# Turning x once by the sum of its halves, with weight splits and transposes moved, in a decoder layer on eight cores

### What does this kernel compute?

```python
xn = rmsnorm(h, g_mix)
proj = xn @ w_in                     # q, k, v, u
q, k = rope(q), rope(k)
o = attend(q, k, v, lam)             # softmax(q1 k1) - lam * softmax(q2 k2), times v
o = rmsnorm(o, g_sub) * (1 - lam_init)
pool_out = pool_mixer(u, ...)
h = h + concat([o, pool_out]) @ w_out
gate, up = split(rmsnorm(h, g_ffn) @ w_gate_up)      # D_FF = 5632
h = h + (silu(gate) * up) @ w_down
h = h + sigmoid(rmsnorm(h, g_ple) @ w_ple_gate) * (p @ w_ple_proj)
y = rmsnorm(h, g_final)
```

### Which lines change?

In words: the load of each quarter of x is made in two halves; x's two halves are added on VectorE (`x_whole`), turned once, and split again out of PSUM into high (ScalarE) and low (VectorE, now a subtraction). Splits of value chunks stand at other places among the evictions. Slots 16 and 17 lie elsewhere and are loaded first at `VP0 + 14` and `VP0 + 16`, not `VP0 + 34` and `VP0 + 35`; the third split buffer is used from `GU0 + 1` on, not `VP0 + 5`. The second norm's matmul stands behind the second output chunk, h's turns one chunk earlier, y is stored in two parts.

```diff
-FIRST_LOADS = {28: 9, 29: 14, VP0 + 5: 10, VP0 + 8: 3, VP0 + 10: 7, VP0 + 11: 8, VP0 + 12: 4, VP0 + 15: 5, VP0 + 16: 6,
-               VP0 + 18: 11, VP0 + 20: 12, VP0 + 22: 13, VP0 + 34: 16, VP0 + 35: 17}
+FIRST_LOADS = {28: 9, 29: 14, VP0 + 5: 10, VP0 + 8: 3, VP0 + 10: 4, VP0 + 11: 7, VP0 + 12: 8, VP0 + 14: 16, VP0 + 16: 17,
+               VP0 + 17: 5, VP0 + 18: 6, VP0 + 20: 11, VP0 + 22: 12, VP0 + 24: 13}
-TURNED_READ = {3: 4, 4: 8, 5: KD, 6: KD}
+TURNED_READ = {3: 4, 4: 8, 16: 12, 17: KD, 5: KD, 6: KD}
-SPLIT_SWITCH = VP0 + 5
+SPLIT_SWITCH = GU0 + 1
...
+        whole = [tmp[:, i * SEQ:(i + 1) * SEQ] for i in range(2)]
...
-                    elif slot in (16, 17) and before is None:
-                        chunk_used(sync, GU0 - 1)
...
-                        sync.dma_start(raws[slot], x_t[c]).then_inc(raw_landed[slot], 16)
+                        sync.dma_start(raws[slot][:, 0:XP // 2], x_t[c][:, 0:XP // 2]).then_inc(x_begun[c], 16)
+                        sync.dma_start(raws[slot][:, XP // 2:XP], x_t[c][:, XP // 2:XP]).then_inc(raw_landed[slot], 16)
...
                 def turn_rows(dt):
-                    for bank, x in ((4, xh3), (5, xl3)):
...
-                        for n in range(4):
-                            ins = turn(ps[:, bank, n * P:(n + 1) * P], x[:, dt, n * P:(n + 1) * P].bitcast(F32), P)
-                        ins.then_inc(S["nat_turned"], 1)
+                    pe.wait_ge(S["x_whole"], dt + 1)
...
+                    for n in range(4):
+                        ins = turn(ps[:, 4 + dt % 2, n * P:(n + 1) * P], whole[dt % 2][:, n * P:(n + 1) * P], P)
+                    ins.then_inc(S["nat_turned"], 1)
...
-                        if i == 0 and n == 0:
+                        if i == 0 and n == 1:
                             o_sums(1)
-                        if i == 1 and n >= 2:
-                            h_turns(n - 2)
+                        if i == 1 and n >= 1:
+                            h_turns(n - 1)
...
-                    nc.scalar.activation(xh3[:, g, 0:SEQ], ps[:, 4, :], ACT.Copy).then_inc(S["nat_high"], 1)
+                    nc.scalar.activation(xh3[:, g, 0:SEQ], ps[:, 4 + g % 2, :], ACT.Copy).then_inc(S["nat_high"], 1)
...
+                def x_whole(g):
...
+                    tt(whole[g % 2], xh3[:, g, 0:SEQ].bitcast(F32), xl3[:, g, 0:SEQ].bitcast(F32), ALU.add).then_inc(S["x_whole"], 1)
...
-                    nc.vector.tensor_copy(xl3[:, g, 0:SEQ], ps[:, 5, :]).then_inc(S["nat_low"], 1)
+                    dve.wait_ge(S["nat_high"], g + 1)
+                    tt(xl3[:, g, 0:SEQ], ps[:, 4 + g % 2, :], xh3[:, g, 0:SEQ].bitcast(F32), ALU.subtract).then_inc(S["nat_low"], 1)
...
-                    if g % 4 in (1, 2):
-                        high_to(value_chunk(g) + 1, g % 4)
+                    if g % 4 == 0:
+                        high_to(value_chunk(g) + 1)
...
-                for n in range(4):
-                    sync.wait_ge(S[("y_even", "y_odd")[n % 2]], n // 2 + 1)
+                for n in range(2):
+                    sync.wait_ge(S["y_even"], n + 1)
+                    sync.wait_ge(S["y_odd"], n + 1)
```

More of the change, by code:

```diff
@@ L255, in layer @@
         S = {n: ctx.enter_context(nc.semaphore(n)) for n in names}
+        x_begun = [ctx.enter_context(nc.semaphore(f"x_begun{i}")) for i in range(PIECES)]
         raw_landed = [ctx.enter_context(nc.semaphore(f"raw_landed{i}")) for i in range(RAW_ALL)]
@@ L270, in layer @@
             xl = sb("x_low", [P, KD * T], F32R, where=front)
-        raw_b = sb("raw_late", [P, 2 * CH])
-        wh_b = sb("w_high2", [P, CH], F32R)
-        wl_b = sb("w_low2", [P, CH], F32R)
+        raw_b = sb("raw_late", [P, 4 * CH])
         sb("pad", [P, KD * T - 4 * CH])
@@ L289, in layer @@
             pl = sb("p_low_sb", [P, 2, R], F32R, where=front)
+            sb("under_w", [P, LEAD - Q4 - 4 * R - 16], where=front)
+            wh_b = sb("w_high2", [P, CH], F32R, where=front)
+            wl_b = sb("w_low2", [P, CH], F32R, where=front)
         raw_d = sb("raw_own", [P, LEAD + 4 * CH])
@@ L316, in layer @@
             + [raw_h[:, i * CH:(i + 1) * CH] for i in range(3)] \
-            + [qu[:, :], wt[:, :]] + [raw_d[:, LEAD + i * CH:LEAD + (i + 1) * CH] for i in range(2)] \
+            + [qu[:, :], wt[:, :]] + [raw_b[:, i * CH:(i + 1) * CH] for i in range(2, 4)] \
             + [keys[:, i * XP:(i + 1) * XP] for i in range(2)]
@@ L480, in _ @@
                         half, src = (XP, CH)[r] // 2, (x_t, weights)[r][0]
-                        sync.dma_start(raws[slot][:, 0:half], src[:, 0:half]).then_inc(S[("x_begun", "w_begun")[r]], 16)
+                        sync.dma_start(raws[slot][:, 0:half], src[:, 0:half]).then_inc((x_begun[0], S["w_begun"])[r], 16)
                     elif kind == "x":
-                        sync.dma_start(raws[slot], x_t[c]).then_inc(raw_landed[slot], 16)
+                        sync.dma_start(raws[slot][:, 0:XP // 2], x_t[c][:, 0:XP // 2]).then_inc(x_begun[c], 16)
+                        sync.dma_start(raws[slot][:, XP // 2:XP], x_t[c][:, XP // 2:XP]).then_inc(raw_landed[slot], 16)
                     else:
@@ L490, in _ @@
                         sync.dma_start(dst, src).then_inc(raw_landed[slot], 16)
-                for n in range(4):
-                    sync.wait_ge(S[("y_even", "y_odd")[n % 2]], n // 2 + 1)
-                    sync.dma_start(y_out[:, n * Q4:(n + 1) * Q4], h[:, n * Q4:(n + 1) * Q4]).then_inc(S["y_stored"], 16)
-                sync.wait_ge(S["y_stored"], 16 * 4)
+                for n in range(2):
+                    sync.wait_ge(S["y_even"], n + 1)
+                    sync.wait_ge(S["y_odd"], n + 1)
+                    q = slice(2 * n * Q4, 2 * (n + 1) * Q4)
+                    sync.dma_start(y_out[:, q], h[:, q]).then_inc(S["y_stored"], 16)
+                sync.wait_ge(S["y_stored"], 16 * 2)
                 sync.wait_ge(S["out_done"], 16 * (4 + SWEEPS))
@@ L651, in sample_turns @@
                     pe.wait_ge(S["sample_scaled"], 1)
-                    pe.wait_ge(S["nat_low"], SAMPLE_MIX + 3)
+                    pe.wait_ge(S["nat_low"], SAMPLE_MIX + 2)
                     for n in range(NPG):
@@ L657, in turn_rows @@
                 def turn_rows(dt):
-                    for bank, x in ((4, xh3), (5, xl3)):
[L660 to L667, removed]
-                        for n in range(4):
-                            ins = turn(ps[:, bank, n * P:(n + 1) * P], x[:, dt, n * P:(n + 1) * P].bitcast(F32), P)
-                        ins.then_inc(S["nat_turned"], 1)
+                    pe.wait_ge(S["x_whole"], dt + 1)
+                    if dt >= 2:
+                        pe.wait_ge(S["nat_low"], dt - 1)
+                    elif dt == 0:
+                        pe.wait_ge(S["h_pooled"], 3)
+                    else:
+                        pe.wait_ge(S["prob_low"], NH)
+                    if dt == SAMPLE_MIX + 3:
+                        pe.wait_ge(S["sample_paired"], 2)
+                    for n in range(4):
+                        ins = turn(ps[:, 4 + dt % 2, n * P:(n + 1) * P], whole[dt % 2][:, n * P:(n + 1) * P], P)
+                    ins.then_inc(S["nat_turned"], 1)
                 def mix_rows(dt):
@@ L719, in sample_values @@
                     pe.wait_ge(S["sample_paired"], 2)
-                    pe.wait_ge(S["nat_high"], KD)
+                    pe.wait_ge(S["nat_low"], KD)
                     for i in range(NH):
@@ L781, in _ @@
                         prob_turns(i + 1)
-                turn_rows(0)
+                    if i == 6:
+                        turn_rows(0)
                 turn_rows(1)
@@ L850, in _ @@
                         rows_chunk(GU0 + 8 * j + i, by_slice(hh), by_slice(hl), 4 * (i % 4), GATE_BANKS[j % 3][i // 4], R, i % 4 == 0, i % 4 == 3)
-                        if j == 0 and i < 2:
-                            h_turns(2 + i)
+                        if j == 0 and i == 0:
+                            h_turns(3)
                         if j and i == 1:
@@ L904, in high_half @@
                     elif c == SPLIT_SWITCH:
-                        act.wait_ge(S["xw_ready"], KD)
+                        chunk_used(act, GU0 - 1)
                     nc.scalar.activation(whs[split_slot(c)][:, q], raws[raw_slot(r)][:, q], ACT.Copy).then_inc(S["w_high"], 1)
@@ L921, in x_high @@
                         k = 4 * p + i
-                        if k < 2:
-                            act.wait_ge(S["x_begun"], 16)
+                        if i < 2:
+                            act.wait_ge(x_begun[p], 16)
                         else:
@@ L944, in _ @@
                 x_high(3)
+                x_square(2)
                 high_to(2)
-                x_square(2)
                 high_to(3)
@@ L1110, in _ @@
                 nat_high(0)
+                high_to(VP0)
                 nat_high(1)
+                high_to(VP0 + 1)
                 xw_high(0)
@@ L1132, in _ @@
                 o_scale(0)
+                high_to(WA0)
```

(81 more changed lines are left out.)

7 lines of the change are left out of this document (3 added, 4 removed).

### What did one profiled run look like?

The page is one execution under the profiler, slowest core; times in us unless marked ns, Lnnn a source line. Parts: engine busy times, 40 slices in busy tenths (PEclk is TensorE's granted clock), DMA queues, the critical chain, the costliest instruction groups (busy, mean ns, idle before and its releaser), DMA issues.

```text
span 792.9 us, 10045 instructions; the slowest of 8 cores (787.0 to 792.9 us)
## 1 busy us (share of the span) xinstructions
PE 736.0 (93%) x3813; PEld 499.7 (63%) x3813; DVE 610.9 (77%) x706; ACT 492.0 (62%) x606; POOL 27.0 (3%) x32
## 2 busy tenths in 40 slices
PE   3979999899999999899999999999999898989994
PEld 3947878688588888455555555555555454545552
DVE  4689677755946658989888988888787778777895
ACT  5766434443533347687777777776666676566874
POOL 1101110000400000000000000000000000000000
PEclk9999999999999999999999999999999999999998
DMA  8984735648863629999999999999999999999991
GB/s 254 329 283 176 252 98 178 214 153 283 251 217 113 212 87 268 300 337 346 342 341 333 344 347 338 336 342 346 343 331 337 347 342 340 324 348 345 344 330 37
DMA packets 35331, 221.77 MB, mean 280 GB/s; under 512 B 3790, under 2 KB 4060, under 8 KB 10448
## 3 DMA queue, kind: packets, MB, share of 16 engines
q1 hardware_dynamic: 33044, 212.79, 79.7%
q0 software_dynamic: 2240, 8.35, 3.4%
HBM read 219.65 MB, written 1.47 MB: 279 GB/s over the span
## 4 chain that ended last, share of the span: by engine, by line
PE 48%; DMA 33%; DVE 13%; ACT 3%; issue 2%; SPq 1%; ACTq 0%; DVEq 0%
DMA raw_own<-in_weights 16%; PE banks L502 10%; PE banks L504 9%; PE banks L503 9%; PE banks L520 6%; DVE w_low L408 6%; PE banks L684 6%; DMA raw_probs<-in_weights 5%; DMA wide<-in_weights 4%; DMA raw<-in_weights 4%; DMA products<-in_weights 3%; ACT w_high L906 2%; PE banks L541 2%; PE banks L708 2%; PE banks L646 1%
## 5 line engine op out<-in xcount | busy, mean ns | idle before, releaser
L502 PE MATMUL banks<-w_high,activations 128*66 128x512 f32 x592 | 235.5, 398 | 19.4 <-DVE w_low L408 15.3
L503 PE MATMUL banks<-w_low,activations 128*66 128x512 f32 x592 | 233.3, 394 | 0.0
L504 PE MATMUL banks<-w_high,activations 128*66 128x512 f32 x592 | 233.1, 394 | 0.0
L408 DVE TENSOR_TENSOR w_low<-raw,w_high 128x1024 fp32r<-128x1024 f32 x120 | 141.2, 1220 | 25.8 <-ACT w_high L906 25.3
L906 ACT ACTIVATE w_high<-raw 128x1024 fp32r<-128x1024 f32 x120 | 121.2, 1052 | 36.8 <-PE banks L520 17.0
L502 PEld LDWEIGHTS banks<-w_high,activations 128*66 128x66 f32 x592 | 80.8, 137 | 85.6 <-issue 18.3
L504 PEld LDWEIGHTS banks<-w_high,activations 128*66 128x66 f32 x592 | 81.0, 137 | 56.6 <-issue 0.6
L408 DVE TENSOR_TENSOR w_low<-raw_own,w_high 128x1024 fp32r<-128x1024 f32 x84 | 98.5, 1220 | 19.7 <-ACT w_high L906 19.5
L503 PEld LDWEIGHTS banks<-w_low,activations 128*66 128x66 f32 x592 | 81.1, 137 | 51.4 <-issue 0.4
L906 ACT ACTIVATE w_high<-raw_own 128x1024 fp32r<-128x1024 f32 x84 | 85.5, 1055 | 26.0 <-DMA raw_own<-in_weights 19.0
L502 PE MATMUL banks<-w_high,x_high_own 128*66 128x512 f32 (+1 forms) x128 | 52.3, 408 | 11.6 <-DVE w_low L408 11.6
(11 more groups left out here) (243 smaller groups left out, 1020.4 us busy)
## 6 DMA issues: line engine op xcount, KB each, us to landing
raw<-in_weights SPq DMA_DIRECT2D x59, 1024.0 KB, 23.1
raw_own<-in_weights SPq DMA_DIRECT2D x42, 1024.0 KB, 32.8
raw_late<-in_weights SPq DMA_DIRECT2D x23, 1024.0 KB, 32.9
raw_probs<-in_weights SPq DMA_DIRECT2D x22, 1024.0 KB, 32.8
wide<-in_weights SPq DMA_DIRECT2D x17, 1024.0 KB, 29.8
qu_rows<-in_weights SPq DMA_DIRECT2D x14, 1024.0 KB, 31.1
queries<-in_weights SPq DMA_DIRECT2D x10, 1024.0 KB, 32.1
raw_x_high<-in_weights SPq DMA_DIRECT2D x7, 1024.0 KB, 25.1
```

The lines of the kernel that those rows point to most:

```text
L408: eng.tensor_tensor(wls[s][:, q], raws[raw_slot(RAW_OF["w", c])][:, q], whs[s][:, q].bitcast(F32), ALU.subtract).then_inc(S["w_low"], 1)
L502: nc.tensor.matmul(out, hi, wh, start=first, stop=False)
L503: nc.tensor.matmul(out, hi, wl, start=False, stop=False)
L504: return nc.tensor.matmul(out, lo, wh, start=False, stop=last)
```

### What were the times without the change?

| | before |
|---|---|
| time, median of 3 runs | 795.65 us (795.65 to 795.86) |
| profiled execution, its time | 794.75 us |
| its span on the slowest core | 792.9 us |
| PE / DVE / ACT busy | 736.0 / 610.9 / 492.0 us |
| DMA moved | 221.77 MB, mean 280 GB/s |

### What happened to the run time?

New time over old: 0.9702, so faster.

The changed kernel takes 772.15 us (median of 8 runs, 770.57 to 774.31), the kernel before on the same chip 796.27 us. The ratio is 0.9702, with a 95% interval of 0.9686 to 0.9718.

A forecast was written before the change was run, and what follows sets the result against it. TensorE paces the value stage, later the weight stream sets the end. 795.65 less 7.0 (turning once), 4.5 (two slots) and 1 (finer x loads, fewer stores) gives 783.2 us, range 777 to 790.

The forecast's parts named there:

- the stream of weights sets the end: From 300 us on the DMA engines are full at 341 GB/s; the stream's start and the megabytes left decide the end.
- Turning x once: Value stage: four transposes a step instead of eight, 0.44 us saved in each of 16 steps, 7.0 us of TensorE.
- The added VectorE work: Value stage: 16 additions of about 0.6 us over 70 us fit, as VectorE has 11.67 of 20 us busy.
- the stream begins about 7 us earlier: Full weight stream behind the value stage: it begins about 7 us earlier through the 7.0 us of TensorE saved by turning once.
- the work ahead of the value stage is worth 1 us: The finer loads of x, together with fewer output stores, were counted as perhaps 1 us.
- Two slots loaded inside the value stage: Two 1 MB slots first loaded while the stream idles: up to 6.2 us, 4 to 5 counted, 4.5 in the sum.
- Earlier splits worth near zero: Earlier splits lie where the stream is full and TensorE has slack to catch up, so near zero.
- the forecast's own rows: Profile windows cited for the value stage: DMA engines carry 0.62 of their time, only 0.25 in the next 20 us.
- the strongest way to a slower end: Two split buffers and a longer chain make steps wait for VectorE; slots free later, stream stalls, 799 us; slower 0.04.
- as the forecast said of that stretch: Norm's matmul, h's transposes and earlier splits: the stream is full and TensorE has slack to catch up, near zero.

The follow-up runs named there:

- the first four experiments: Second chip: changed kernel with x in whole quarters (783.6 us), VectorE's old order (789.15), the old table of first loads (786.64) or x turned twice (787.41) put back.

### Why was the prediction wrong in size and right in direction?

The forecast was 783.2 us and 777 to 790; measured were 772.15 us.

**That the stream of weights sets the end: right.** From about 300 us on the weight loads run without a pause, at 340 GB/s after and 341 before, and the kernel gains what the stream gains ahead of that. The lead at the 100th MB and at the 190th is the same, 26.7 and 26.9 us on the slowest core; as a mean over the cores it is 25.6 us at the 190th and 25.4 in the spans.

**Turning x once, counted as 7.0 us: right, and a little less.** A step of the value stage has four transposes, 0.44 us in all, instead of eight, 0.88 us, and the stage went from 67.9 to 61.6 us, 6.3 us less. With x turned twice again, and all else changed, the loads behind the stage were issued 5.8 us later. The added VectorE work did fit: TensorE waits for 0.3 us in all between 205 and 290 us of the changed kernel.

**That the stream begins about 7 us earlier, and that the work ahead of the value stage is worth 1 us: wrong, and the largest miss.** The value stage begins 10.7 us earlier already, and the 6.3 us of the turning come on top. The forecast looked at the finer loads of x and passed over VectorE's order between 75 and 195 us, which is in the same diff. There four passes of 1.22 us over the old keys, and the rotation of a tile of keys, stood between the scores and a weight split; TensorE waited 2.71 us until 143.8 us and then ran near 1.2 GHz, with a granted clock of 0.57 from 144 to 148 us. With everything ahead of the stage put back the first mixing group came 9.9 us later, and the kernel took 782.0 us against 771.2 beside it (781.5 against 770.8 by the lowest times). With VectorE's order alone put back that wait returned and the mixing began 7.0 us later; with x loaded in whole quarters it began 2.3 us later, and between these two kernels, on the same chip, the times differ by 5.6 us and that mark by 4.7.

**Two slots loaded inside the value stage, counted as 4.5 us: about right, as far as the runs show.** With the table of first loads alone put back the kernel took 786.6 us, 3.0 more than the kernel with x in whole quarters beside it, whose value stage starts 2.3 us later. That makes about 5 us, an estimate, as the changed kernel did not run on that chip. At the end of the stage the changed kernel has two MB more on their way. Why it is 5 and not the full 6.2 us was not traced.

**Earlier splits worth near zero, as they lie where the stream is full: wrong.** The value chunks' splits lie ahead of that, where the stream was empty. Before, the last half of one split, of the first chunk for the second half of the values, stood behind the eviction of the last mixing group of the value stage. SyncE held one load for it until 292 us, and two loads behind it whose slots had been free since 289.1, so that the DMA engines were busy for 0.02 of the time from 285 to 295 us. The window of 280 to 300 us with its 0.25 was in the forecast's own rows; what ended that pause was not asked. With the splits and the table put back together, the pause came back, and the kernel took 782.7 us against 771.2 (782.4 against 770.8 by the lowest times). Of these 11.5 us the table is about 5, so the place of the splits is some 6 us where nothing was counted. With the table put back alone the pause did not come back: the load that had waited until 292 us went out ahead of the last mixing group's end (268.1 us), so it is the splits that cause it.

**The third split buffer's later use, in the strongest way to a slower end: no loss that shows.** In and behind the value stage TensorE waited for 0.3 us in all up to 290 us. Between 290 and 345 us it waited 7.1 us in front of the transposes of h, for VectorE's sums. Whether this comes from having two split buffers or from h's transposes standing one chunk earlier was not separated, and neither was run by itself. The stream was full there, and TensorE caught up later, as the forecast said of that stretch.

So the main cause of the 24 us is that the weight stream comes to its full rate about 20 us earlier (its loads behind the value stage at 272.48 us and not at 292.43), with two MB more loaded. In the two traces 10.7 us of the lead were gained ahead of the value stage by the new order, mainly VectorE's, 6.3 by turning once, 2.9 by the pause that is gone, through value chunks that are split ahead of evictions, and 6.2 by the two MB in the two slots: 26.1 us. Put back one at a time, the front, the turning and the splits with the slots cost 10.9, about 6 and 11.5 us, together more than the 24 of the whole change, so they are not quite independent. The steps of the forecast that failed are the 1 us for all that lies ahead of the value stage, where putting it back cost 10.9 us, and the nothing for the value chunks' splits, where putting them back cost some 6 us.

### What carries over to other kernels?

When a saturated stream sets the end, look for the pauses ahead of it and ask of each one which wait ended it: one load held for a late split holds every load behind it, also those whose slots are free, so the place of one short operation behind an eviction can cost as much as the loads themselves. Read the whole diff against the timeline, also the parts that the change's name doesn't mention: reordering VectorE so that long passes with no hurry fill its idle time, and don't stand ahead of the next weight split, was worth about 7 us here, as much as the change in the kernel's name. Ask of a wait of TensorE also whether a slower clock follows it. And set a put-back kernel against others of the same chip: against a ratio from another chip the two slots seemed worth 2.8 us, beside their neighbours about 5.

### What did the runs show of the hardware that was not expected?

- A wait of 2.71 us of TensorE, ahead of which it had been busy, was followed by about 4 us at a lower granted clock (0.57 over 144 to 148 us before; 0.50 with everything ahead of the value stage put back), so the wait cost about 1.8 us more than its own length: nine matmuls of 0.43 us or so instead of 0.23. Not every wait does this: in the changed kernel one of 3.40 us was followed by a granted clock of 0.64 (326 to 330 us), and one of 2.01 us by the full clock (318 to 322 us, 1.00).
- The level of the steady stream differs from chip to chip: on the chip of the first four experiments the kernel before took 807.6 us and not 796.27. There the 60th to the 190th MB took 407 to 410 us on the slowest cores, against 403 in both traces of the first chip. Experiments of some microseconds need the changed kernel beside them on the same chip, or a mark in the trace ahead of the steady part.
